# A third grid for the depthwise convolutions, scan outputs of one direction a step later, channel sums behind the next gate

## The diff under test

The kernel gets a third grid, placed over `FL` and zeroed by POOL once `FL` has been read; tiles 4 and 7 use it, and tiles 4 to 7 are copied one tile earlier in ACT's order. In the scan DVE writes the output of direction 1 of a step in the next step, behind the scores, and both cell sums follow the output of direction 0; in the last step it lies ahead of the split of the o weights. The mean of the first half and its variance move from behind gate products 7 and 8 to behind 8 and 9, those of the second half stay where they were. POOL's fill of V's column of ones waits for the last convolution.

```diff
@@ -223,6 +223,11 @@
     t.cacc2 = sb("conv_acc_ctx", [P, NCTX])
     t.FL = sb("FL", [36, TA])
     t.XHC = sb("ctxT_hi", [P, KD, NCTX], F32R)
+
+    behind_xhc = free
+    t.grid.append(sb("grid2", [P, (ROWS + 2) * (GRID_W + 2)], at=made["FL"]))
+    t.gctx.append(sb("gctx2", [P, NCTX + 2], at=made["lnscale"] + 96))
+    free = behind_xhc
 
     t.maskt = sb("mask", [P, 2, P], at=behind_lstm)
     t.ld = [[sb(f"ld{d}_{n}", [P, NH, P]) for n in range(2)] for d in range(2)]
@@ -367,6 +372,8 @@
     v_raw = [m.rearrange("p (k n) -> p k n", k=2) for m in (t.wslot[2][:, 0:1024], t.wslot[2][:, 1024:2048], t.ga1b[:, :], t.ga2b[:, :])]
     V_COLS = lambda n: slice(2 * n, 2 * n + 2)
     gate_parts = lambda c: t.QT[:, SPANS.index((c, 512 if c else 256)), 0:512 if c else 256]
+
+    grid_of = (0, 1, 0, 1, 2, 0, 1, 2)
 
     cacc = [t.cacc[:, :], t.memory[:, :, :, :].rearrange("p a b n -> p (a b n)")]
     kw = [m[:, :, :].rearrange("p a (b j) -> p (a b) j", b=2) for m in (t.K2T, t.V2)]
@@ -1247,10 +1254,10 @@
             if c in (12, 14):
                 pointwise_step((c - 12) // 2)
             b2_product(n, t2, half, ("gsilu", tile, half))
-            if c in (7, 10):
-                mean_step((c - 7) // 3)
-            elif c in (8, 11):
-                variance_step((c - 8) // 3)
+            if c in (8, 10):
+                mean_step((c - 8) // 2)
+            elif c in (9, 11):
+                variance_step((c - 9) // 2)
 
 
         def out_product(bank, j, k, wh, wl):
@@ -1350,9 +1357,12 @@
 
         def pads(tile):
             blk = tile // 4
-            pad, cpad = t.grid[tile % 2][:, :].rearrange("p (r w) -> p r w", w=GRID_W + 2), t.gctx[tile % 2]
-            if tile > 1:
-                ac.wait_ge(*at("conv", tile - 2))
+            pad, cpad = t.grid[grid_of[tile]][:, :].rearrange("p (r w) -> p r w", w=GRID_W + 2), t.gctx[grid_of[tile]]
+            if tile == 4:
+                ac.wait_ge(*at("pads2_zeroed"))
+            elif tile > 1:
+
+                ac.wait_ge(*at("conv", tile - 2 if tile < 4 else tile - 3))
             for c, n in SPANS if blk else SPANS[1:]:
                 ac.wait_ge(*at("qk_filled", tile, c))
                 if c == 0:
@@ -1408,8 +1418,10 @@
         ac.activation(WA, WA, ACT.Exp).then_inc(*up("gates_ac", "wa"))
         split_qk(7)
         for tile in range(1, 8):
-            if 2 <= tile < 7:
-                pads(tile + 1)
+            if tile == 2:
+                pads(3)
+            if 2 <= tile < 6:
+                pads(tile + 2)
             silu_keys(tile)
             if tile == 3:
                 split_v()
@@ -1989,6 +2001,42 @@
         ve.wait_ge(*at("qk_silu", 7))
         ve.wait_ge(*at("conv", 7))
         settle(ve.memset(t.CS[:, :, :, :], 0.0), "cell_zero")
+        def scan_output(s, d):
+
+            a_, b_ = psum[4 * d + 2], psum[4 * d + 3]
+            c = chunk_at(s, d)
+
+            ve.wait_ge(*at("num", s, d, 1))
+            raw = all_banks[:, 4 * d + 2:4 * d + 4, 0:258].rearrange("p b (h j) -> p b h j", h=2)[:, :, :, DH]
+            em_col = t.COL[:, c, 24 + 4 * d:28 + 4 * d].rearrange("p (b h) -> p b h", b=2)
+            dn = t.den[d][:, :, :].rearrange("p (b h) a -> p b (h a)", b=2)
+            settle(ve.tensor_tensor(dn, raw, em_col, ALU.max), "den", s, d, 0)
+            settle(ve.scalar_tensor_tensor(dn, raw, -1.0, dn, ALU.mult, ALU.max), "den", s, d, 1)
+            settle(ve.reciprocal(t.den[d][:, :, :], t.den[d][:, :, :]), "den", s, d, 2)
+            if s > 2:
+
+                ve.wait_ge(*at("h", s - 1, 1 - d) if d == 0 else at("h", s, 0))
+            for h in range(NH):
+                o = t.H[:, c - 2, blocks(h)]
+                num = (a_ if h < 2 else b_)[:, (h % 2) * 129:(h % 2) * 129 + DH]
+                if s < 2 + TT // 2:
+                    ins = ve.tensor_scalar(o, num, t.den[d][:, h, :], None, ALU.mult)
+                else:
+                    ins = ve.scalar_tensor_tensor(o, num, t.den[d][:, h, :], o, ALU.mult, ALU.add)
+            ins.then_inc(*up("h", s, d))
+
+        def add_to_cell(s, d):
+            s_, t_ = psum[4 * d], psum[4 * d + 1]
+            ve.wait_ge(*at("added", s, d))
+            ve.wait_ge(*at("end", s, d))
+            if s >= 2:
+                ve.wait_ge(*at("num", s, d, 1))
+            for h in range(NH):
+                o = t.CS[:, d, h, :]
+                u = (t_ if h < 2 else s_)[:, (h % 2) * 129:(h % 2) * 129 + 129]
+                ins = ve.scalar_tensor_tensor(o, o, t.dec_end[d][:, h, :], u, ALU.mult, ALU.add)
+            ins.then_inc(*up("cell", s, d))
+
         for s in range(STEPS):
             outputs = s >= 2
             for d in range(2):
@@ -2004,42 +2052,22 @@
                     ve.wait_ge(*at("k_by_q", s, d))
                     ve.wait_ge(*at("e", s, d))
                     ve.tensor_tensor(t.em[d][:, :, :], as_heads(s_), t.em[d][:, :, :], ALU.mult).then_inc(*up("p", s, d))
+            if s > 2:
+                scan_output(s - 1, 1)
             if s == STEPS - 1:
 
                 for k in range(KD):
                     ve.wait_ge(*at("w_hi", "o", k))
                     ve.tensor_tensor(t.WOL[:, k, :], as_cols(t.wslot[2])[:, k, :], t.WOH[:, k, :].bitcast(F32), ALU.subtract).then_inc(*up("w_lo", "o", k))
+            if outputs:
+                scan_output(s, 0)
+            if s == STEPS - 1:
+                scan_output(s, 1)
+                continue
             for d in range(2):
-                s_, t_, a_, b_ = (psum[4 * d + n] for n in range(4))
-                c = chunk_at(s, d)
-                if outputs:
-
-                    ve.wait_ge(*at("num", s, d, 1))
-                    raw = all_banks[:, 4 * d + 2:4 * d + 4, 0:258].rearrange("p b (h j) -> p b h j", h=2)[:, :, :, DH]
-                    em_col = t.COL[:, c, 24 + 4 * d:28 + 4 * d].rearrange("p (b h) -> p b h", b=2)
-                    dn = t.den[d][:, :, :].rearrange("p (b h) a -> p b (h a)", b=2)
-                    settle(ve.tensor_tensor(dn, raw, em_col, ALU.max), "den", s, d, 0)
-                    settle(ve.scalar_tensor_tensor(dn, raw, -1.0, dn, ALU.mult, ALU.max), "den", s, d, 1)
-                    settle(ve.reciprocal(t.den[d][:, :, :], t.den[d][:, :, :]), "den", s, d, 2)
-                    for h in range(NH):
-                        o = t.H[:, c - 2, blocks(h)]
-                        num = (a_ if h < 2 else b_)[:, (h % 2) * 129:(h % 2) * 129 + DH]
-
-                        if s < 2 + TT // 2:
-                            ins = ve.tensor_scalar(o, num, t.den[d][:, h, :], None, ALU.mult)
-                        else:
-                            ins = ve.scalar_tensor_tensor(o, num, t.den[d][:, h, :], o, ALU.mult, ALU.add)
-                    ins.then_inc(*up("h", s, d))
-                if s == STEPS - 1:
-                    continue
-                ve.wait_ge(*at("added", s, d))
-                ve.wait_ge(*at("end", s, d))
-                for h in range(NH):
-                    o = t.CS[:, d, h, :]
-                    u = (t_ if h < 2 else s_)[:, (h % 2) * 129:(h % 2) * 129 + 129]
-                    ins = ve.scalar_tensor_tensor(o, o, t.dec_end[d][:, h, :], u, ALU.mult, ALU.add)
-                ins.then_inc(*up("cell", s, d))
-            ve.wait_ge(*(at("cell", s, 1) if s < 4 else at("h", s, 1)))
+                add_to_cell(s, d)
+            ve.wait_ge(*at("cell", s, 1))
+        ve.wait_ge(*at("h", STEPS - 1, 1))
 
         def split_pair(raw, hi, name, event):
             ve.wait_ge(*at("w_hi", name, event))
@@ -2552,10 +2580,17 @@
         po.memset(t.lnscale[:, :], 0.5 * math.log(DH))
         for n, x in enumerate((IG, FL[:, :], CU, M)):
             po.memset(x, 0.0).then_inc(*up("gates_zeroed", n))
-        for n, x in enumerate(t.grid + t.gctx):
+        for n, x in enumerate(t.grid[:2] + t.gctx[:2]):
             po.memset(x[:, :], 0.0).then_inc(*up("pads_zeroed", n))
 
+        po.wait_ge(*at("packed"))
+        po.wait_ge(*at("ld_stored"))
+        po.wait_ge(*at("gates_ac", "wa"))
+        for n, x in enumerate((t.grid[2], t.gctx[2])):
+            po.memset(x[:, :], 0.0).then_inc(*up("pads2_zeroed", n))
+
         po.wait_ge(*at("qk_filled", 7, 768))
+        po.wait_ge(*at("conv", 7))
         po.memset(t.V[:, :, :, DH:DH + 1], 1.0).then_inc(*up("ones_col"))
         po.wait_ge(*at("mask"))
         po.wait_ge(*at("conv", 7))
```

More of the change, by code:

```diff
@@ L89 @@
 KIND_OF |= {name: "gating_ve" for name in "sgw wt vn_ve ca ya yb one_hot xsum".split()}
-KIND_OF |= {name: "zeroed" for name in "silu_pad_zero wg_pad gates_zeroed pads_zeroed h_zero ones ones_col b2_zeros".split()}
+KIND_OF |= {name: "zeroed" for name in "silu_pad_zero wg_pad gates_zeroed pads_zeroed pads2_zeroed h_zero ones ones_col b2_zeros".split()}
 class Signals:
```

## What the kernel has to compute

```python
def grid_conv(u, w, rows):            # depthwise 3x3, in mlstm_inputs before silu
    ug = u.reshape(b, rows, l // rows, ch)
    out = lax.conv_general_dilated(ug, w[:, :, None, :], (1, 1), 'SAME', ..., feature_group_count=ch)

def step(carry, inp):                 # mlstm_scan, one chunk; run forward and backward (bidir_mlstm)
    ...
    num = einsum('bhjs,bhsd->bhjd', s, vc) + dec[..., None] * einsum('bhjk,bhkv->bhjv', qc, c0)
    den = s.sum(-1) + dec * einsum('bhjk,bhk->bhj', qc, n0)
    hc = num / jnp.maximum(jnp.abs(den), jnp.exp(-m))[..., None]
    ...
    c_new = dn[..., None, None] * c0 + einsum('bhs,bhsk,bhsv->bhkv', wa, kc, vc)

def conformer_conv(a, g, w_dw, b_dw, ln_g, ln_b, w_pw):   # second block
    h = a * jax.nn.sigmoid(g)
    h = causal_depthwise_conv(h, w_dw) + b_dw             # 31 taps
    h = jax.nn.silu(layer_norm(h, ln_g, ln_b))            # mean and variance over channels
    return h @ w_pw
```

## Baseline

| | |
|---|---|
| median of 3 runs | 1921.49 us (1919.72 to 1926.55) |
| profiled execution | 1921.78 us, span 1920.5 us |
| mean granted PE clock | 0.983 |
| PE busy | 1833.7 us, 95% |
| DVE busy | 1294.9 us, 67% |
| ACT busy | 861.2 us, 45% |
| chain that ended last | PE 73%, DVE 17%, ACT 4%, DMA 4%, issue 2% |

### Its profile

One profiled execution on the slowest core, in us unless ns is written; L12 is line 12 of the kernel. 1 busy time (PEld: TensorE's weight loads), 2 busy tenths in 40 slices (PEclk: granted clock), 3 DMA queues, 4 the chain that ended last, 5 costly groups with the idle time before them and its releaser, 6 DMA issues.

```text
span 1920.5 us, 21984 instructions
## 1 busy us (share of the span) xinstructions
PE 1833.7 (95%) x8840; PEld 1497.6 (78%) x8840; DVE 1294.9 (67%) x1547; ACT 861.2 (45%) x1120; POOL 197.2 (10%) x107
## 2 busy tenths in 40 slices
PE   6989999999999999579999999999999999999998
PEld 4678898878888888468888888888767888867887
DVE  4799687882222254678998998989972657975245
ACT  6522343131212133547878878878743224234210
POOL 0100250000000000001123311211000000300003
PEclk9999999999999999789999999999999999999999
DMA  9110414621102142659999999999942101110412
GB/s 341 53 38 1 133 47 156 219 77 41 59 33 66 33 177 115 257 204 350 397 384 403 392 392 402 392 395 390 369 181 66 45 26 42 45 44 23 169 51 88
DMA packets 109095, 340.67 MB, mean 177 GB/s; under 512 B 9601, under 2 KB 54630, under 8 KB 84418
## 3 DMA queue, kind: packets, MB, share of 16 engines
q1 hardware_dynamic: 98434, 312.97, 42.8%
q0 software_dynamic: 4464, 16.25, 3.2%
q10 hardware_dynamic: 6096, 10.05, 1.4%
HBM read 314.31 MB, written 24.68 MB: 177 GB/s over the span
## 4 chain that ended last, share of the span: by engine, by line
PE 73%; DVE 17%; ACT 4%; DMA 4%; issue 2%; SPq 0%; DVEq 0%; ACTq 0%
PE banks L1040 7%; PE banks L1042 7%; PE banks L1041 7%; PE banks L1101 4%; PE banks L1102 4%; PE banks L1103 4%; PE banks L804 3%; PE banks L803 3%; PE banks L805 3%; DVE expert_w_lo L2248 3%; PE banks L1260 2%; PE banks L1258 2%; PE banks L1259 2%; DMA FT<-in_w_ada 2%; DMA wslot<-in_experts 2%
## 5 line engine op out<-in xcount | busy, mean ns | idle before, releaser
L2248 DVE TENSOR_TENSOR expert_w_lo<-wslot,expert_w_hi 128x2048 fp32r<-128x2048 f32 x192 | 430.9, 2284 | 15.9 <-ACT expert_w_hi L1581 15.9
L1581 ACT CAST expert_w_hi<-wslot 128x2048 fp32r<-128x2048 f32 x192 | 358.2, 1913 | 40.1 <-DMA wslot<-in_experts 39.4
L1040 PE MATMUL banks<-expert_w_hi,expert_xT_hi 128*128 128x512 f32 x512 | 202.2, 395 | 3.1 <-DVE expert_xT_lo L2253 3.1
L1042 PE MATMUL banks<-expert_w_hi,expert_xT_lo 128*128 128x512 f32 x512 | 200.5, 392 | 0.0
L1041 PE MATMUL banks<-expert_w_lo,expert_xT_hi 128*128 128x512 f32 x512 | 200.4, 391 | 0.0
L1101 PE MATMUL banks<-XFT_hi,block_w_hi 128*128 128x512 f32 x416 | 169.0, 406 | 1.3 <-ACT HT L1673 1.3
L1103 PE MATMUL banks<-XFT_hi,block_w_lo 128*128 128x512 f32 x416 | 164.9, 396 | 0.0
L1102 PE MATMUL banks<-XFT_lo,block_w_hi 128*128 128x512 f32 x416 | 164.9, 396 | 0.0
L803 PE MATMUL banks<-XT_hi,bslot_part 128*128 128x512 f32 x320 | 124.8, 390 | 0.0
L805 PE MATMUL banks<-XT_hi,bslot_part 128*128 128x512 f32 x320 | 124.5, 389 | 0.0
L804 PE MATMUL banks<-XT_lo,bslot_part 128*128 128x512 f32 x320 | 124.5, 389 | 0.0
(11 more groups left out here) (480 smaller groups left out, 3730.3 us busy)
## 6 DMA issues: line engine op xcount, KB each, us to landing
wslot<-in_experts SPq DMA_DIRECT2D x192, 1024.0 KB, 10.1
FT<-in_w_ada SPq DMA_DIRECT2D x16, 1024.0 KB, 5.2
wslot<-in_w_in SPq DMA_DIRECT2D x14, 1024.0 KB, 5.0
wslot<-in_w_ada SPq DMA_DIRECT2D x3, 2048.0 KB, 15.5
ld<-ld_rows SPq DMA_DIRECT2D x20, 256.0 KB, 3.4
x_rows<-in_x SPq DMA_DIRECT2D x8, 512.0 KB, 7.9
wslot<-in_qk_tiles SPq DMA_DIRECT2D x8, 512.0 KB, 3.6
bslot<-in_branch_f SPq DMA_DIRECT2D x8, 512.0 KB, 3.5
```

What stands on the lines that cost most here:

```text
L1040: pe.matmul(bank[:, :], x_hi[:, kk, :], t.e_hi[r][:, k, :], start=kk == 0, stop=False)
L1042: mm = pe.matmul(bank[:, :], x_lo[:, kk, :], t.e_hi[r][:, k, :], start=False, stop=kk == KD - 1)
L1581: ac.copy(t.e_hi[r][:, :, :], e_raw[r]).then_inc(*up("e_hi", n))
L2248: ve.tensor_tensor(t.e_lo[r][:, :, :], e_raw[r], t.e_hi[r][:, :, :].bitcast(F32), ALU.subtract).then_inc(*up("e_lo", n))
```

## On the chip

The edit hardly moved the run time (-0.26%).

The changed kernel takes 1917.04 us in the median of 15 runs (1911.38 to 1920.9), the kernel before 1920.79 us (1918.6 to 1929.5, 15 runs). The ratio is 0.9974, 95% interval 0.9963 to 0.9985: 3.75 us shorter by the medians, 2.9 to 7.1 us by the interval. The forecast was 1912.0 us, 9.5 us shorter than the 1921.5 us known by then.

A forecast was written before the change was run, and what follows sets the result against it. The prediction took the matrix engine, working 95% of the span, to bound the kernel where the change acts. Credits of 6.5, 0.5 and 2.5 us sum to 9.5 of 1921.5 us, giving 1912.0 us, range 1906 to 1919.

The forecast's parts named there:

- Conformer: Gate products: later first-half sums hide the matrix engine's 4.2 us wait and the half clock behind it; 6.5 us credited.
- Convolutions: Convolution stage: third grid removes 7.8 us, but the matrix engine stops about 4.5 us for COL's bank; 0.5 us credited.
- Scan: Scan: deferred output clears the way for cell sums waited on 4.9 us, about 1 us lost last step; 2.5 us credited.
- The way to slower: Direction 1's numerators lose 1.13 us in each of seven scan steps, conformer's wait only moves to the variance: about 1929 us.

## Afterwards

### Why the prediction was right in its direction and too large

The time fell by 3.75 us where 9.5 us were forecast; 1917.04 us lies inside the range of 1906 to 1919 us. **The main cause of the small gain: in the conformer PE's order was changed, but not ACT's and DVE's, so PE's wait moved from the first mean (4.2 us) to the second variance (3.6 us) instead of going away.** From the second block's first product to its first output product the kernel went from 382.6 to 380.7 us; with the steps moved on all three engines, in the kernel before, it takes 376.1 us.

- *Conformer, credited 6.5 us, measured 1.9 us. This is the step that failed.* It held that some 5 us of work ahead of the sum hide the 4.2 us wait, and set nothing against this for the second half of the tokens. The first half came out so: that wait is gone. But DVE kept its centring (the subtraction of the mean) next after gate 7 and stood 2.81 us there for a sum now made behind product 8; ACT stood 4.86 us for that centring ahead of its squares, with the copies of the pooling branch and gate 8 behind them, and DVE's gate 8, a weight split and gate 9 came late in turn. PE met this at the second half: 3.6 us of waiting, then clock 0.72 over 6 us. Moving PE's order alone in the kernel before gave the same wait and the same 380.7 us; moving it on PE, ACT and DVE left 0.7 us of waiting, clock 1.00 and 6.5 us less than before. The Trainium skill, "PSUM — Partial Sum Buffer", section "Engine vs sequencer instructions", says that the queues of ScalarE, VectorE and GpSimdE are strictly first in, first out. The trace agrees: ACT's copies of the pooling branch started at 1726.46 us behind the squares, though PE had ended their sums by 1717 us.
- *Convolutions, credited 0.5 us, measured 1.0 us, which is not clear of the scatter.* The forecast was that the third grid takes away 7.8 us of PE's time, and that PE then stops about 4.5 us for the bank that the copy to COL frees, with another fall of the clock. The trace has a wait of 4.4 us and a clock of 0.58, and DVE's convolutions did not move, 135.7 us from the first to the last before and after. From the first context product to the scan it took 107.7 us instead of 108.7; but of four more profiles with the old two grids three took 108.7 us and one 107.6 us, in which PE's clock was back at 1.00 sooner behind the same 5.0 us wait. What bounds this stage was shown by taking the wait for COL away too: with the copy ahead of convolution 4, PE waited 6.6 us in front of the scan for work behind DVE's last convolution. The scan began 1.1 us earlier and took 1.9 us longer, its first 4 us at clock 0.50.
- *Scan, credited 2.5 us, measured 2.6 us in the trace (85.8 to 83.2 us).* PE's waits there fell from 4.9 + 1.1 us for cell sums to 1.4 us, with 0.9 us of new waits for the deferred outputs. The forecast loss of about 1 us in the last step came too: the last numerators start 5.2 us behind the end of the last cell sum instead of 4.3 us. Most of it is one of those new waits: the numerators wait 0.7 us for the deferred output itself, not for the split of the o weights. Timed by itself this part measured 0.9997 (0.9982 to 1.0012), so its share of the time rests on the stage in the trace.
- *The way to slower*, that the deferred output delays the numerators in each of seven steps, cost 0.9 us in all, in two waits. Its other half, a conformer wait that only moves to the variance, is what happened, at the second half.
- *The whole.* The stages of the change sum to 5.5 us, of which 1.0 us is not clear of scatter, and the interval of the time is 2.9 to 7.1 us. Stages that the change doesn't touch vary by as much: the first q product started at 53.0 to 58.3 us in seven profiles, with the same program of PE up to there. That the time lies inside the range is owed to the width of the range: the largest term of the sum, 6.5 us, brought 1.9 us.

### What to carry to other kernels

A step that several engines share has a place in each of their programs; when it is moved on one engine, look up where the others have it, since an engine that waits for it also holds back all that stands behind. When a wait is hidden, follow the ring of PSUM banks, which the fills share in turn, to the next one: ask which engine would set the end of the stage if that wait were free. Where parts gain one to three microseconds in a time that scatters by more, compare the stages of the traces, and take the scatter of a stage from profiles in which it was not changed.

### What the runs showed of the hardware

The granted clock of PE adds to the price of a wait, here by up to two thirds of its length. Behind waits of 4.2, 4.4 and 5.0 us it was 0.50 to 0.58, at or near the lower level of 1.2 GHz, for some 5.5 us of dense work, 2.3 to 2.9 us lost each time (the stretch times what is missing from 1.00). Behind 3.6 us it was 0.72 over 6 us, 1.7 us lost, and there the work began at 1.00 and ran about 3 us at 0.50 in between. Behind 6.6 us it was 0.50 over the next 4 us. Behind 0.7 us it stayed at 1.00. The price is not fixed: behind the same 5.0 us wait of the convolutions, with the same code, it was 0.50 over 5.7 us of work in the profile before, and for about 3 us in the profile with PE's conformer sums alone moved. The Trainium skill, "TensorE: Matmul & The Clock Gate", section "What's actually happening", says that the throttled state is the default and activity releases it, which these windows agree with.

In the router, where PE has little work, the clock differs between profiles of the same code. PE's windows of 7 us from the first sum of the router's logits on, first with the scan's part alone, then with the conformer's sums moved on all three engines:

```profile
783.00:790.00 7.00, 4.98 (x28) 0.60 1.02 363
```

```profile
785.40:792.40 7.00, 3.97 (x34) 1.00 1.01 366
```

The stage from that first sum to the first expert product took 58.3 us in the profile before and 61.8 us with the scan's part alone, but 61.7 us with PE's sums alone, where the scan is as before. So the scan isn't the cause. Over the seven profiles the stage goes with the clock of that window: 58.3 to 58.7 us in three at 0.94 to 1.00, 60.7 us in two at 0.73, 61.7 and 61.8 us in two at 0.57 and 0.60. What decides the clock there was not tried.
